# Prompt attention scores from rounded high and low parts of queries and keys instead of plain float32

**Trace summary.** How to read it: one execution, slowest core, us unless ns; L and a number is a source line. 1 busy time by engine, 2 the same in 40 slices (tenths; PEclk the granted TensorE clock), 3 DMA queues, 4 the chain that set the end, 5 groups by cost and what they waited for, 6 DMA issues and landing times. The chain is left out here.

```text
span 3498.9 us, 48783 instructions
## 1 busy us (share of the span) xinstructions
PE 3179.9 (91%) x17491; PEld 2581.9 (74%) x17492; DVE 1216.6 (35%) x1670; ACT 967.8 (28%) x1330; POOL 1035.3 (30%) x796
## 2 busy tenths in 40 slices
PE   8999999999999998988999957889989899898970
PEld 8999999999999975667888845546557565464740
DVE  4322222100111135883101153425244444343457
ACT  4000000000000024771101124445445545354452
POOL 3444444444344310224445523111111111111110
PEclk9999999999999999999999968999999999999995
DMA  4112111222222284215435538889797989979798
GB/s 154 55 57 67 55 55 55 69 69 64 88 89 64 80 310 149 69 43 198 146 118 168 160 128 268 334 332 382 275 392 276 398 307 348 391 282 393 288 371 361
DMA packets 312559, 691.88 MB, mean 198 GB/s; under 512 B 26599, under 2 KB 155191, under 8 KB 269746
## 3 DMA queue, kind: packets, MB, share of 16 engines
q1 hardware_dynamic: 258740, 585.75, 46.0%
q10 hardware_dynamic: 37163, 66.14, 5.0%
q0 software_dynamic: 16576, 38.90, 3.2%
HBM read 666.70 MB, written 87.43 MB: 216 GB/s over the span
## 5 line engine op out<-in xcount | busy, mean ns | idle before, releaser
L295 PE MATMUL p_z<-hT_hi,p_w_hi 128*128 128x384 f32 x2256 | 755.3, 335 | 2.4 <-DVE p_xs L432 2.4
L297 PE MATMUL p_z<-hT_hi,p_w_lo 128*128 128x384 f32 x2256 | 753.8, 334 | 0.0
L296 PE MATMUL p_z<-hT_lo,p_w_hi 128*128 128x384 f32 x2256 | 753.7, 334 | 0.0
L2145 DVE TENSOR_TENSOR e_w_lo<-expert_raw,e_w_hi 128x2048 fp32r<-128x2048 f32 x160 | 365.5, 2293 | 193.8 <-ACT e_w_hi L2013 192.9
L295 PEld LDWEIGHTS p_z<-hT_hi,p_w_hi 128*128 128x128 f32 x2256 | 423.5, 188 | 2.7 <-DVE p_xs L432 2.7
L296 PEld LDWEIGHTS p_z<-hT_lo,p_w_hi 128*128 128x128 f32 x2256 | 423.5, 188 | 0.0
L297 PEld LDWEIGHTS p_z<-hT_hi,p_w_lo 128*128 128x128 f32 x2256 | 423.5, 188 | 0.0
L277 POOL TENSOR_TENSOR p_w_raw<-p_w_raw,gain 128x1024 f32<-128x1024 f32 x96 | 182.3, 1899 | 670.3 <-issue 332.5
L2013 ACT ACTIVATE e_w_hi<-expert_raw 128x2048 fp32r<-128x2048 f32 x160 | 306.3, 1916 | 236.0 <-PE e_gu L1855 124.8
L1679 POOL COPY e_gather_idx<-e_table 128x2 int32 (+1 forms) x33 | 10.5, 318 | 825.9 <-PE e_t L1786 626.1
L283 POOL TENSOR_TENSOR p_w_lo<-p_w_raw,p_w_hi 128x1024 fp32r<-128x1024 f32 x96 | 237.7, 2476 | 7.7
(11 more groups left out here) (375 smaller groups left out, 4959.7 us busy)
## 6 DMA issues: line engine op xcount, KB each, us to landing
expert_raw<-w_ei SPq DMA_DIRECT2D x256, 1024.0 KB, 9.6
expert_raw<-w_eo SPq DMA_DIRECT2D x128, 1024.0 KB, 11.5
p_w_raw<-w_in SPq DMA_DIRECT2D x96, 512.0 KB, 3.9
m_w_raw<-w_out SPq DMA_DIRECT2D x64, 512.0 KB, 4.2
d_k<-cache_k SPq DMA_DIRECT2D x8, 2048.0 KB, 14.4
d_v<-cache_v SPq DMA_DIRECT2D x8, 2048.0 KB, 9.9
rows_back<-expert_rows SPq DMA_DIRECT2D x12, 1024.0 KB, 15.6
n_x<-x SPq DMA_DIRECT2D x9, 1024.0 KB, 5.0
```

The source lines that it names most:

```text
L295: pe.matmul(out, w_hi[:, k, :], x_hi[:, xk, cols], start=(k == 0), stop=False)
L296: pe.matmul(out, w_hi[:, k, :], x_lo[:, xk, cols], start=False, stop=False)
L297: mm = pe.matmul(out, w_lo[:, k, :], x_hi[:, xk, cols], start=False, stop=(k == KT - 1))
L2145: dve.tensor_tensor(w_lo[:, s, :], raw[:, r, :], w_hi[:, s, :], ALU.subtract).then_inc(lo_done[r], 1)
```

**Timings so far.**

| | before |
|---|---|
| median of three runs | 3503.54 us |
| profiled execution, own time | 3500.58 us |
| its span | 3498.9 us |
| TensorE busy | 3179.9 us (91%) |
| VectorE, ScalarE, GpSimd busy | 1216.6, 967.8, 1035.3 us |
| mean granted TensorE clock | 0.961 |
| first and last score product of the prompt (L1030) start | 1352.8 and 1579.8 us |
| load of head 0 (L841) is issued | 1342.36 us |
| load of 2,048 KB of past keys, issue to landing | 14.4 us |
| rounding copy of 1,152 columns on ScalarE (L534), each | 1169 ns |

**Task.**

```python
h = rms_norm(x); z = h @ w_in                     # columns: B | C | x_in | q | k | v
def diff_attend(q, k, v, mask, lam):              # prompt: blocks of 128 query rows
    s = einsum('bqhmd,bkhmd->bmhqk', q, k) * 64 ** -0.5
    s = where(mask, s, -inf)
    p = softmax(s, axis=-1)
    a = p[:, 0] - lam * p[:, 1]
    return einsum('bhqk,bkhe->bqhe', a, v)
o = rms_norm(o, head_norm) * (1 - lam_init)
x = x + concat(conv, o) @ w_out                   # then the experts
```

**Modification.** The projection no longer stores queries and keys as one float32 tensor. For each of the 16 query and key chunks it stores the streams' 128 columns as they are (`new_cols`), and of the prompt's 1,024 columns a rounded part (`qk_hi`, a copy on ScalarE) and the remainder (`qk_lo`, a subtraction on VectorE). A head's slot then holds the rounded query twice (once on either half of the partitions), the key's rounded part and remainder stacked over 128 partitions per map, and the query's remainder. The score of a tile and map is one rounded product over 128 rows (rounded query with both key parts) and one over 64 rows (query's remainder with the key's rounded part), instead of one float32 product over 64 rows. Eight loads (3 MB) replace three (1.5 MB) per head, the load of head 1 moves from the end of `phase_decode` to the start of `phase_attend`, the first loads of output weights move behind head 6's loads, and head 7's output takes head 4's place in SBUF after that has been turned.

```diff
@@ phase_project, VectorE
+                def keep_e_lo(n):
+                    dve.wait_ge(hi_ready, n + 1)
+                    dve.wait_ge(lo_stored, 16 * n + 1)
+                    c.hold(dve)
+                    dve.tensor_tensor(e_lo[:, 0:PROMPT], e[:, 0:PROMPT], e_hi[:, 0:PROMPT], ALU.subtract).then_inc(lo_ready, 1)
...
                 with dve.Fori(0, CH) as t:
+                    dve.wait_ge(lo_ready, t + CH + 1)
...
+                    keep_e_lo(t + CH)
@@ phase_project, ScalarE
+                def store_parts(n):
+                    act.wait_ge(e_ready, n + CH + 1)
+                    act.dma_start(part_of(io.new_cols, n), e[:, PROMPT:TOK]).then_inc(e_stored, 16)
+                    act.wait_ge(hi_stored, 16 * (n + CH) + 1)
+                    c.hold(act)
+                    act.activation(e_hi[:, 0:PROMPT], e[:, 0:PROMPT], ACT.Copy).then_inc(hi_ready, 1)
+                    act.wait_ge(hi_ready, n + CH + 1)
+                    act.dma_start(part_of(io.qk_hi, n), e_hi[:, 0:PROMPT].bitcast(F32)).then_inc(hi_stored, 16)
+                    act.wait_ge(lo_ready, n + CH + 2)
+                    act.dma_start(part_of(io.qk_lo, n), e_lo[:, 0:PROMPT].bitcast(F32)).then_inc(lo_stored, 16)
                 with act.Fori(0, CH) as t:
-                    act.wait_ge(e_ready, t + CH + 1)
-                    act.dma_start(io.chunks[ds(t + CH, 1), :, :].rearrange("a p n -> (a p) n"), e[:]).then_inc(e_stored, 16)
+                    store_parts(t)
@@ phase_decode, SyncE
-                for h in range(2):
-                    load_head(c, sp, h, q_heads, k_heads, v_heads, head_loaded)
-                    store_rows(STREAMS - 2 + h)
+                load_head(c, sp, 0, heads, head_loaded)
+                for b in range(STREAMS - 2, STREAMS):
+                    store_rows(b)
@@ load_head
+    for half in halves:
+        load(slot.q_twice[half], io.qk_hi[h].rearrange("(m d) n -> d m n", m=2))
+    for m in range(2):
+        load(slot.k_parts[halves[m], m, :], io.qk_hi[h + CH, halves[m], :])
+        load(slot.k_parts[halves[1 - m], m, :], io.qk_lo[h + CH, halves[m], :])
+    load(slot.q_rest[:], io.qk_lo[h])
@@ phase_attend, SyncE
+                load_head(c, sp, 1, heads, head_loaded)
...
-                for i in range(FIRST_UNITS):
-                    first_weights.load(sp, i)
                 for h in range(2, HEADS):
                     sp.wait_ge(weighed, QT * (h - 1))
-                    load_head(c, sp, h, q, k_rows, v, head_loaded)
+                    load_head(c, sp, h, heads, head_loaded)
+                    if h == 6:
+                        sp.wait_ge(out_turned, OUTS_OF_STREAMS)
+                        for i in range(FIRST_UNITS):
+                            first_weights.load(sp, i)
@@ phase_attend, TensorE
-                    for b in range(0, w, 512):
-                        e = min(b + 512, w)
+                    banks = [(b, min(b + 512, w)) for b in range(0, w, 512)]
+                    for b, e in banks:
+                        for m in range(2):
+                            pe.matmul(s_ps[kind][:, m, b:e], slot.q_twice[:, m, mine], slot.k_parts[:, m, b:e], start=True, stop=False)
+                    for b, e in banks:
                         for m in range(2):
                             part = slice(m * DH, (m + 1) * DH)
-                            pe.matmul(s_ps[kind][:, m, b:e], q[part, s, i * P:(i + 1) * P], k_rows[part, s, b:e], start=True, stop=e < w)
+                            pe.matmul(s_ps[kind][:, m, b:e], slot.q_rest[part, mine], slot.k_parts[part, m, b:e], start=False, stop=e < w)
@@ phase_attend, ScalarE, keep_o
+                    if kind == BIG and n == PER_HEAD * (HEADS - 1):
+                        act.wait_ge(out_turned, OUTS_BEFORE_AGAIN)
```

More of the change, by code:

```diff
@@ L360, in _ @@
                     load(sp, t + NCONV, lambda half: w[half, :, :, ds(t * P + 3 * DC, P)])
-                sp.wait_ge(lo_ready, CH + 1)
-                sp.wait_ge(hi_stored, 16 * CH + 1)
-                sp.wait_ge(lo_stored, 16 * CH + 1)
+                sp.wait_ge(lo_ready, 3 * CH + 1)
+                sp.wait_ge(hi_stored, 16 * 3 * CH + 1)
+                sp.wait_ge(lo_stored, 16 * 3 * CH + 1)
                 st.load_keys(sp, 0)
@@ L366, in _ @@
                 sp.wait_ge(half0_used, N + 1)
-                sp.dma_start(st.q[:], io.chunks[CH:2 * CH, :, PROMPT:TOK].rearrange("h p n -> p h n")).then_inc(st.q_loaded, 16)
-                sp.dma_start(st.kn[:], io.chunks[2 * CH:3 * CH, :, PROMPT:TOK].rearrange("h p n -> p h n")).then_inc(st.kn_loaded, 16)
+                sp.dma_start(st.q[:], io.new_cols[0:CH].rearrange("h p n -> p h n")).then_inc(st.q_loaded, 16)
+                sp.dma_start(st.kn[:], io.new_cols[CH:2 * CH].rearrange("h p n -> p h n")).then_inc(st.kn_loaded, 16)
                 st.load_keys(sp, 1)
@@ L510, in _ @@
                 dve.tensor_copy(tail_rows[:].rearrange("p (a q) -> p a q", a=2), tp[0:2 + 2 * STREAMS, 0:2, :]).then_inc(tail_kept, 1)
+                dve.wait_ge(lo_ready, 2 * CH + 1)
                 keep_e(0, 16 * CH)
-                with dve.Fori(1, CH + 1) as m:
+                keep_e_lo(2 * CH)
+                with dve.Fori(1, CH) as m:
                     keep_rows(m - 1)
+                    dve.wait_ge(lo_ready, m + 2 * CH + 1)
                     keep_e(m, (m + CH) * 16)
+                    keep_e_lo(m + 2 * CH)
+                keep_rows(CH - 1)
+                dve.wait_ge(lo_ready, 3 * CH + 1)
+                keep_e(CH, 16 * 2 * CH)
                 with dve.Fori(CH + 1, 2 * CH - 1) as m:
@@ L538, in _, with part_of @@
                     act.dma_start(io.conv_lo[ds(t, 1), :, :].rearrange("a p n -> (a p) n"), e_lo[:].bitcast(F32)).then_inc(lo_stored, 16)
+                def part_of(dram, n):
+                    return dram[ds(n, 1), :, :].rearrange("a p n -> (a p) n")
+                def store_parts(n):
[8 more added lines that the diff above has]
+                    act.dma_start(part_of(io.qk_lo, n), e_lo[:, 0:PROMPT].bitcast(F32)).then_inc(lo_stored, 16)
                 with act.Fori(0, CH) as t:
-                    act.wait_ge(e_ready, t + CH + 1)
-                    act.dma_start(io.chunks[ds(t + CH, 1), :, :].rearrange("a p n -> (a p) n"), e[:]).then_inc(e_stored, 16)
+                    store_parts(t)
                 def store_rows(dram, m, done):
@@ L549, in _ @@
                 with act.Fori(0, CH) as m:
-                    act.wait_ge(e_ready, m + 2 * CH + 1)
-                    act.dma_start(io.chunks[ds(m + 2 * CH, 1), :, :].rearrange("a p n -> (a p) n"), e[:]).then_inc(e_stored, 16)
+                    store_parts(m + CH)
                     store_rows(io.k_all, m, m)
@@ L558, in phase_project @@
     return ((tail_stored, 16), (rows_stored, 16 * 2 * CH + 1), (e_stored, 16 * 2 * CH + 1),
-            (hi_stored, 16 * CH + 1), (lo_stored, 16 * CH + 1))
+            (hi_stored, 16 * 3 * CH + 1), (lo_stored, 16 * 3 * CH + 1))
 def head_norm(dve, o, ssq, rstd, step, root_ready):
@@ L626, in keep_keys, with phase_decode @@
         act.activation(self.kT[b % 2][:, h, :], t_ps[:, h % 2, :], ACT.Copy).then_inc(self.kT_ready[h % 2], 1)
-def phase_decode(c, st, projected, q_heads, k_heads, v_heads, head_loaded):
+def phase_decode(c, st, projected, heads, head_loaded):
     nc, io, sem = c.nc, c.io, c.sem
@@ L835, in phase_decode, with __init__, sb, load_head @@
     return tuple((o_stored[s], 16 * HG * (STREAMS // 2)) for s in range(2))
[L838 to L846, removed]
+class HeadSlot:
+    LOADS = 8
+    def __init__(self, nc, mem, n):
+        def sb(name, shape, dt):
+            return mem.enter_context(nc.sbuf_tensor(f"a_{name}{n}", shape, dt))
+        self.q_twice, self.q_rest = sb("q_twice", [P, 2, PROMPT], F32R), sb("q_rest", [P, PROMPT], F32R)
+        self.k_parts, self.v = sb("k_parts", [P, 2, PROMPT], F32R), sb("v", [P, PROMPT // P, VD], F32)
+def load_head(c, sp, h, heads, head_loaded):
+    slot, loaded, io = heads[h % 2], head_loaded[h % 2], c.io
+    halves = (slice(0, DH), slice(DH, P))
+    def load(out, dram):
+        sp.dma_start(out.bitcast(F32), dram).then_inc(loaded, 16)
+    for half in halves:
[4 more added lines that the diff above has]
+    load(slot.q_rest[:], io.qk_lo[h])
+    sp.dma_start(slot.v[:], io.v_all[0:PROMPT, h * VD:(h + 1) * VD].rearrange("(t p) e -> p t e", p=P)).then_inc(loaded, 16)
+def phase_attend(c, o_hi, o_lo, o, so, heads, head_loaded, streams_stored, first_weights, z):
     nc, io, sem = c.nc, c.io, c.sem
@@ L866, in phase_attend @@
     FIRST_UNITS = 2
+    AGAIN = 4
+    OUTS_BEFORE_AGAIN = 2 + 2 * (AGAIN + 1)
+    OUTS_BEFORE_SPLITS = 2 + 2 * AGAIN
+    OUTS_OF_STREAMS = 2
     ROUNDED, LEFT = {26: 0, 30: 1}, {28: 0, 31: 1}
@@ L869, in phase_attend, with slot_of @@
     OUTS_OF_UNITS = 2 + 2 * UNIT_HEADS
+    def slot_of(h):
+        return h if h < HEADS - 1 else AGAIN
     def out_at(n):
@@ L889, in sb @@
```

(47 more changed lines are left out.)

**After the run.** The kernel now needs 1.3% more time.

| | before | after |
|---|---|---|
| median of four runs each | 3503.11 us | 3548.86 us (3545.55 to 3550.72) |
| ratio after to before | | 1.0128, 95% interval 1.0116 to 1.0141 |
| profiled execution, own time and span | 3500.58 and 3498.9 us | 3547.75 and 3546.1 us |
| TensorE busy | 3179.9 us | 3187.4 us |
| mean granted TensorE clock | 0.961 | 0.954 |

A forecast was written before the change was run, and what follows sets the result against it. It took TensorE and VectorE as near their limit in the attention stage, with VectorE bounding next. A gain of 11 us against 3 us at the start gave 8 us less: 3495.5 us, range 3483 to 3509.

The forecast's parts named there:

- The cost of the doubled load: Start of the attention stage: head 0 brings 3 MB instead of 1.5, issued 10 us before the first score; adds 3 us.
- a gain of 11 us: Attention stage: VectorE's waits on TensorE, about 10 us over 227 us, plus a shorter way from scores to maximum.
- strongest way to a slower kernel: Attention stage: pairs stay bound by VectorE, doubled loads delay each head's first scores, 6 us or more at start; 3510 us.
- TensorE's work falls by 0.5 to 1.0 us a pair.: Attention stage scores: 2.5 us a pair of tiles becomes 1.5 to 2.0 us; 16 to 32 us over 32 pairs.
- The 2.5 us for a pair in float32: Attention stage before: scores hold TensorE for 37.38 us in a 100 us window of 15 pairs, 2.5 us each.
- the 0.44 ns a column of the projection: Projection's rounded products of 384 columns take 169 ns each; this rate was used for the new wide and narrow score products.
- VectorE comes next, so that 11 us of TensorE's saving arrive.: Attention stage: VectorE's own 5.6 us a pair lets little of TensorE's saving shorten the pair; 11 us taken as gain.
- VectorE's wait for TensorE's transposes: Attention stage: VectorE waits on TensorE 6.4 us in 150, about 10 us over the stage's 227 us, counted towards the gain.
- The splits in the projection cost nothing that ends last: Projection: a chunk is 24 us of products; VectorE, 12.63% busy, and idle ScalarE each get a little over 1 us more.

**Why the prediction was wrong.**

The main cause of the 46 us: from head 2 on, each head's queries, keys and values land after TensorE is ready for its scores. With the change TensorE stands still six times for these loads, 35.4 us in all, and what it does next runs at a granted clock of 0.50 at first; the attention stage, from the first to the last score product of a wide tile, grows from 219.8 to 261.8 us. Issuing the loads of queries and keys earlier, with every byte and product of the change kept, brought the kernel back to 1.0005 of the time before (0.9995 to 1.0015), and keeping the loads but going back to float32 products left it at 1.0130.

Point by point:

- *The cost of the doubled load.* The prediction put 3 us on it at the start of the stage and nothing at the heads behind, and set that against a gain of 11 us. This is the step that failed: at heads 2 to 7 the scores waited 35.4 us for loads, and leaving those loads out shortened the stage by 44.3 us. At the start nothing was lost to the load: the first score started 4.2 us after the streams' last output in both kernels. The 3 us rested on a load issued at 1342.36 us, 10 us before the first score, which the table of the profile before takes for head 0's; it was head 1's, and head 0's had gone out at 1331.20, 21.6 us before. The price was due at heads 2 to 7. A slot is freed only when the head two before has had its last product with the values, and the scores run ahead of those products, so a load had 9.0 us. The 1.5 MB needed about 7 us of that (the last issued 0.8 us after the first, landing 5.9 us later); the 3 MB needed 15.1 us. One subtraction on the trace of before, load issue to first score of the next head, would have shown 2 us to spare. The prediction did name this mechanism as its strongest way to a slower kernel, with 6 us or more at the start alone and 3510 us in all, where 3548.86 us were measured.
- *The time of a load.* Twice the bytes is not all of it. Six of the eight loads go to 64 partitions each, and while they pass 174 to 307 GB/s are moved; the loads before, to all 128, ran mostly at 300 to 455. The same 3 MB in six loads over all 128 partitions cut the waits from 35.4 to 10.5 us and the stage to 229.8 us. The Trainium skill, "SBUF — State Buffer", section "Door 1: The DMA port swizzle (why `[64,N]` ≈ `[32,N]`)", says that partitions 0 to 63 are reached over half of the ports, with 196 GB/s against 328 for all 128 in loads of 1 MiB; the traces agree in direction, at somewhat higher rates, 218 GB/s in 6 us of loads to 64 partitions and 395 GB/s in 5 us of loads to 128. The Trainium skill, "DMA: Bandwidth & Descriptors", section "Rules for kernel authors", adds that two transfers to the two halves serialize and that one over 128 partitions is to be used; the kernel before with its loads cut into halves agrees, at mostly 150 to 290 GB/s.
- *"TensorE's work falls by 0.5 to 1.0 us a pair."* Measured from start to start, the scores did not get cheaper. Without loads in the way, the scores of a head's eight tiles take 8.66 us from the first product to the mask, where float32 took 8.60. Two sizes were off. The 2.5 us for a pair in float32 were busy time, whose modelled ends reach into the next instructions; from start to start a pair takes 2.15 us. And the rounded products did not keep the 0.44 ns a column of the projection, from which their time was worked out: 2,048 columns over 128 rows took 1.11 us (0.54 ns) and as many over 64 rows 0.58 us (0.28 ns), and the narrowest tile went from 0.33 to 0.51 us.
- *VectorE comes next, so that 11 us of TensorE's saving arrive.* That VectorE is nearly full was right: with no loads in the way it is busy 85.30 of 100 us, as before with 84.66. But the gain was 2.3 us in the stage (217.5 against 219.8 us), and VectorE's wait for TensorE's transposes, which was to go, stayed (6.7 us in 150, against 6.4).
- *The splits in the projection cost nothing that ends last.* Right: from 400 to 1200 us, where they all lie, TensorE is busy for all 800.00 us in both kernels, while VectorE goes from 120 to 146 us and ScalarE from 5 to 22.
- The clock was left out. How the 44 us divide between the standstill itself (35.4 us), the lower clock and the refilling of the other engines was not measured apart.

**What to carry to other kernels.**

When a change makes a prefetched tile larger, compute for the steady state, not only for the start, how long the buffer is free before its first reader needs it, and set the new load time against that: issue to landing, in the shape in which it is loaded. Splitting a buffer's release by its readers (queries and keys after the scores, values after their products) can give back the whole loss, as here, without moving one byte less. And take the cost of the instructions that are to be replaced from start to start, not from busy time, before a saving is claimed.

**What the runs showed of the hardware that was not expected.**

- Loads to 64 partitions: mostly 150 to 307 GB/s, where loads of the same bytes to 128 partitions ran mostly at 300 to 455, although both halves were loaded one behind the other on one queue. The DMA engines showed as fully busy in both cases (a share of 1.05 at 218 GB/s, of 1.00 at 395).
- Float32 products over 64 rows, the two maps on different halves of the partitions, cost no more per score than a rounded product over 128 rows and one over 64: 8.60 against 8.66 us for a head.
- In the changed kernel all six pauses of TensorE before a head's scores, 4.9 to 7.4 us each, were followed by a granted clock of 0.50 (1.2 GHz), at which the first four products of 512 columns over 128 rows took 1.94 to 2.08 us instead of 1.18.
